# Half of the last but one chunk's up projection in the last stick-breaking stage, and its down projection beside the last latent attention

### Which function is being tuned?

```python
h = rmsnorm(x, g_mix); p = h @ w_in          # q, k, v of stick-breaking heads, latents of the others
# stick-breaking: 8 heads of 64, 128-query blocks
log_beta = jax.nn.log_sigmoid(z)
log_keep = jnp.where(visible, jax.nn.log_sigmoid(-z), 0.0)
tail = lax.cumsum(log_keep, axis=3, reverse=True) - log_keep
a = jnp.where(visible, jnp.exp(log_beta + tail), 0.0)          # o_sb = a @ v
# latent attention: causal softmax, 8 heads                     # o_mla = softmax(s) @ v
x = x + concat(rmsnorm(o_sb), rmsnorm(o_mla)) @ w_out
u = causal_depthwise_conv(rmsnorm(x, g_ffn) @ w_up)             # width 3
gate, val = u[..., :D_FF], u[..., D_FF:]                        # D_FF = 2816
x = x + (jax.nn.silu(gate) * val) @ w_down
return rmsnorm(x, g_final)
```

### What was edited?

The first 11 of the 22 up-projection columns of chunk 6 go from the latent stage of chunk 7 to the end of the list woven into the stick-breaking stage of chunk 7. The other 11 stay in the latent stage, followed there by the 16 `dn` steps of chunk 6, which the tail no longer has. In the tail the final norm of chunk 6 and the reload come between the steps of chunk 7's output norm.

```diff
     def y_tail():
 
         p, d = NU - 1, NU - 2
-        st = [("dn", d, 0), ("qo", p, 0), ("dn", d, 1), ("qo", p, 1), ("on", p, 0), ("dn", d, 2), ("on", p, 1), ("otr", p, 0), ("dn", d, 3), ("qo", p, 2),
-              ("otr", p, 1), ("dn", d, 4), ("on", p, 2), ("qo", p, 3), ("dn", d, 5), ("on", p, 3), ("otr", p, 2), ("dn", d, 6), ("otr", p, 3)]
-        st += [("dn", d, i) for i in range(7, 14)]
-        st += [("qe", d, 0), ("dn", d, 14), ("en", d, 0), ("xl", p, 0), ("qe", d, 1), ("dn", d, 15), ("en", d, 1), ("xl", p, 1), ("qe", d, 2),
-               ("en", d, 2), ("xl", p, 2), ("qe", d, 3), ("en", d, 3), ("xl", p, 3)]
+        st = [("qo", p, 0), ("qo", p, 1), ("on", p, 0), ("qe", d, 0), ("otr", p, 0), ("on", p, 1), ("en", d, 0), ("xl", p, 0), ("qo", p, 2),
+              ("otr", p, 1), ("on", p, 2), ("qe", d, 1), ("otr", p, 2), ("qo", p, 3), ("en", d, 1), ("xl", p, 1), ("on", p, 3), ("qe", d, 2),
+              ("otr", p, 3), ("en", d, 2), ("xl", p, 2), ("qe", d, 3), ("en", d, 3), ("xl", p, 3)]
         st += [("op", p, i) for i in range(5)]
...
-        ORDER += woven(x_sb(u), dense)
-        ORDER += woven(x_ml(u), y_up(u - 1) if u >= 1 else [])
+        half = y_up(u - 1)
+        half = half.index(("ug", u - 1, NJ // 2)) if u == NU - 1 else 0
+        ORDER += woven(x_sb(u), dense + y_up(u - 1)[:half])
+        ORDER += woven(x_ml(u), y_up(u - 1)[half:] + [("dn", u - 1, k) for k in range(16 if u == NU - 1 else 0)] if u >= 1 else [])
```

### What did one profiled run look like?

How to read it: one execution, slowest core, us unless ns; L and a number is a source line. 1 busy time by engine, 2 the same in 40 slices (tenths; PEclk the granted TensorE clock), 3 DMA queues, 4 the chain that set the end, 5 groups by cost and what they waited for, 6 DMA issues and landing times.

```text
span 2740.7 us, 64711 instructions; the slowest of 8 cores (2728.6 to 2740.7 us)
## 1 busy us (share of the span) xinstructions
PE 2244.9 (82%) x17568; PEld 1400.0 (51%) x17568; DVE 1506.2 (55%) x3120; ACT 1818.5 (66%) x4040; POOL 308.6 (11%) x671
## 2 busy tenths in 40 slices
PE   4354567888998889888998889898899887898696
PEld 3232344465645664565556664465554454545445
DVE  4321334854585458745776467753566534575383
ACT  3243454577676876778777877788777888785252
POOL 2110010210021002200121002200012100011020
PEclk9677689999999999999999999999999998999798
DMA  7849557444444444244444335333244133243452
GB/s 160 191 100 147 105 99 207 127 128 149 142 136 112 163 137 137 84 128 154 148 133 116 120 111 174 109 115 106 95 132 130 47 115 118 82 127 99 141 151 87
DMA packets 125108, 346.71 MB, mean 127 GB/s; under 512 B 12800, under 2 KB 45312, under 8 KB 124288
## 3 DMA queue, kind: packets, MB, share of 16 engines
q1 hardware_dynamic: 120928, 317.55, 37.0%
q0 software_dynamic: 3840, 25.04, 7.0%
HBM read 324.12 MB, written 60.75 MB: 140 GB/s over the span
## 4 chain that ended last, share of the span: by engine, by line
PE 51%; DVE 13%; issue 12%; ACT 11%; DMA 7%; POOL 2%; SPq 1%; DVEq 1%; ACTq 1%; another core or an unknown queue 1%; POOLq 0%
PE pb L830 11%; PE pb L820 10%; DVE arena L1248 4%; DVE arena L1249 3%; PE pb L809 3%; PE pb L656 3%; PE pb L764 3%; PE pb L671 3%; PE pb L674 3%; PE pb L703 3%; POOL arena L1327 2%; ACT arena L898 2%; ACT arena L1002 2%; DMA arena<-x 2%; PE pb L723 2%
## 5 line engine op out<-in xcount | busy, mean ns | idle before, releaser
L820 PE MATMUL pb<-arena 128*128 128x512 bf16 x2816 | 662.2, 380 | 22.4 <-DVE arena L1249 19.3
L820 PEld LDWEIGHTS pb<-arena 128*128 128x128 bf16 x2816 | 258.5, 98 | 315.1 <-issue 46.0
L888 ACT ACTIVATE arena<-pb 128x512 bf16<-128x512 f32 (+3 forms) x640 | 345.8, 540 | 77.9 <-PE pb L687 74.9
L907 ACT ACTIVATE arena<-pb 128x512 bf16<-128x512 f32 (+3 forms) x640 | 313.3, 537 | 124.8 <-PE pb L723 63.2
L1037 DVE TENSOR_TENSOR arena<-arena 128x512 bf16<-128x512 bf16 (+8 forms) x1146 | 319.9, 295 | 131.2 <-PE pb L674 36.2
L1002 ACT ACTIVATE arena<-pb,arena 128x512 f32<-128x512 f32 x352 | 274.8, 781 | 176.6 <-POOL arena L1327 165.2
L879 ACT ACTIVATE arena<-pb 128x512 f32<-128x512 f32 (+3 forms) x640 | 344.0, 537 | 55.7 <-PE pb L659 36.0
L898 ACT ACTIVATE arena<-arena 128x512 bf16<-128x512 f32 (+3 forms) x640 | 368.5, 576 | 15.1 <-DVE arena L1037 12.8
L656 PE MATMUL pb<-arena 128*128 128x512 bf16 (+3 forms) x640 | 227.9, 357 | 174.8 <-ACT arena L888 163.4
L1327 POOL TENSOR_TENSOR arena<-arena 128x512 bf16<-128x512 f32 x176 | 192.0, 1091 | 1492.2 <-DVE arena L1259 1335.2
L830 PE MATMUL pb<-arena 128*128 128x256 bf16 x2816 | 336.4, 279 | 25.6 <-POOL arena L1327 22.4
(11 more groups left out here) (102 smaller groups left out, 2852.9 us busy)
## 6 DMA issues: line engine op xcount, KB each, us to landing
arena<-b_up SPq DMA_DIRECT2D x176, 512.0 KB, 4.1
arena<-b_dn SPq DMA_DIRECT2D x64, 512.0 KB, 4.4
arena<-x SPq DMA_DIRECT2D x60, 512.0 KB, 6.9
arena<-b_in SPq DMA_DIRECT2D x42, 512.0 KB, 4.9
out<-arena SPq DMA_DIRECT2D x32, 512.0 KB, 4.3
arena<-b_out SPq DMA_DIRECT2D x28, 512.0 KB, 6.2
arena<-b_dn SPq DMA_DIRECT2D x32, 384.0 KB, 5.2
b_up<-w_up POOLq DMA_DIRECT2D x22, 512.0 KB, 23.8
```

The lines of the kernel that those rows point to most:

```text
L820: ins = pe.matmul(p[:], lhsT=wu[:, kc, part * 128:(part + 1) * 128], rhs=hF[:, kc, :], start=(kc == 0), stop=(kc == 7))
L888: act.activation(out=a_sb[k % 4][:, 0:n], in_=p[:, 0:n], func=AF.Exp).then_inc(freed((u, "c", s3)))
L907: act.activation(out=a_sb[k % 4][:, 0:n], in_=p[:, 0:n], func=AF.Exp, scale=MLA_SCALE).then_inc(freed((u, "mz", s1)))
```

### How fast was the old version?

| | |
|---|---|
| Time, median of 3 runs | 2744.68 us (2738.93 to 2745.49) |
| Profiled execution: time, span of its slowest core | 2742.47 us, 2740.7 us (core 5; all cores 2728.6 to 2740.7) |
| Busy over the span | TensorE 82%, ScalarE 66%, VectorE 55%, GpSimd 11% |
| Stick-breaking stage of chunk 6 | 1755 to 2005 us of the span |
| Latent stage of chunk 6 | 2005 to 2137 us |
| Stick-breaking stage of chunk 7 | 2139 to 2361 us |
| Latent stage of chunk 7 | 2363 to 2503 us |
| Tail: down projection of chunk 6 | 2503 to 2547 us |
| Tail: final norm of chunk 6, reload, output projection of chunk 7 | 2547 to 2597 us |
| Tail: up projection of chunk 7 | 2597 to 2689 us |
| Tail: down projection and final norm of chunk 7 | 2689 to 2741 us |

### What was expected?

ScalarE was taken as the nearest limit of the last stick-breaking stage, TensorE as the bound of the last latent stage. 56 - 5 - 37 = 14 us slower gave about 2758 us, range 2738 to 2776 (8 in 10).

### Faster or slower?

The edit cost 0.6% of the run time.

| | before | after |
|---|---|---|
| Time, median of 4 runs each, same chip | 2742.85 us (2738.93 to 2745.49) | 2758.89 us (2755.94 to 2762.52) |
| Ratio | | 1.006, 95% interval 1.004 to 1.008 |
| Profiled execution: span of its slowest core | 2740.7 us (core 5) | 2758.8 us (core 4) |
| ScalarE busy over the span | 1818.5 us | 1843.8 us |

The change makes the kernel 0.6% slower, 16.0 us by the medians.

A forecast was written before the change was run, and what follows sets the result against it.

The forecast's parts named there:

- the stick-breaking stage: Last stick-breaking stage, chunk 7: 86 pieces take 168 us, the other 42 about 110; sum 278 us, 56 us more.
- That the gate's tanh would swap tables among the stick-breaking pieces: Last stick-breaking stage: each moved tanh between Ln pieces needs a table load, the next Ln another, 1.28 us each.
- Their number: Table loads added in the last stick-breaking stage: 22 for 11 tanh, 28 us of ScalarE.
- The moved work itself: Last stick-breaking stage: 11 columns add 39 us TensorE, 23 us ScalarE; without swap cost the stage grows by 28 us.
- The latent stage: Last latent stage: 39 us of columns go, 40 us of down projection come, waits shift; 5 us less.
- The tail: After the last latent stage: without the 40 us down projection, norms start some 7 us in; chain ends about 37 us sooner.
- The rival: Last stick-breaking stage: no swaps per column, or hidden in ScalarE idle time; grows 28 us, kernel about 2731 us; faster: 0.12.

### Why was the prediction right, and which of its terms were off?

The main cause: 18 loads of ScalarE's function tables, which the moved columns force in the last stick-breaking stage. They cost 24.8 us, more than the whole loss. The forecast was 14 us slower, 2758 us; measured was 16 us slower, 2758.9 us. That the two times lie 1 us apart is luck: the stick-breaking stage was forecast 4 us too long and the tail's gain 1 us too small, the latent stage 7 us too short, and the sum started from a median 2 us above the later one.

- **That the gate's tanh would swap tables among the stick-breaking pieces: right.** The latent stage uses `Exp` and tanh, the stick-breaking pieces `Exp` and `Ln`, and before, the tables were swapped once a stage. After, there are 9 more loads at the tanh and 9 more at the `Ln`, 1.283 us each in the trace. With `Exp` in place of tanh in the ten moved gates (which changes their values and nothing else) the loads were gone, the stage fell from 275.6 to 250.8 us, and the kernel took 2731.5 us, 0.9962 of the time before. With nine one-element tanh put into the kernel before, and nothing moved, the same stage grew from 223.6 to 248.4 us and the kernel took 2765.5 us, 1.0078 of before. Taken out, the swaps are worth 24.8 us; put in, 24.8 with about 1 us for the nine tanh themselves.
- **Their number: 22 forecast, 18 found.** The list is cut at the up step of the twelfth column, and a column's gate comes after the next column's up step: ten gates, not eleven, lie in the stage, and the last comes behind the last `Ln`. Each load cost 1.38 us, not 1.28, which made up a part; in all the 28 us forecast was 3 us too much.
- **The moved work itself: 28 us forecast, 27.2 measured** (223.6 to 250.8 us with the swaps gone). The forecast took the pace of the same stage of the chunk before, 1.95 us a piece, for the denser first 86 pieces. After, 93 pieces took 182.4 us, 1.96 each. In the rest, with the swaps in, ScalarE was at its limit, as forecast, busy 97% of the time: 35 pieces took 93.2 us, 2.66 each, where the forecast had 42 in about 110, 2.62 each.
- **The latent stage: 5 us less forecast, 2.4 more measured; this step was wrong.** It exchanged 11 columns for the down projection about evenly: TensorE's busy time in the stage went from 129.3 to 127.1 us. The wait at its start shrank by less than 3 us: in the first 20 us TensorE was idle 4.1 us before and 1.4 after. But the wait for the last gate, moved in from the tail, was undersized: ahead of the first down-projection step TensorE stood idle 3.27 and 3.15 us, the first until an `Exp` behind that gate in ScalarE's order, the second until the gate itself. From 2485 to 2490 us it worked 0.69 of 5 us, and the clock granted there was 0.56; the first down-projection step then took 3.92 us, the next 2.40. Of TensorE's two levels, 1.2 and 2.4 GHz, 0.56 is near the lower: the engine had been all but idle just before.
- **The tail: 37 us less forecast, 38.1 measured, by errors that cancel.** The first final norm of chunk 6 started 14 us after the last latent `Exp`, not about 7, as `Ln`, its table load and chunk 7's own norms came first. But from there to the last x it took 27 us, not 32, and not by one store and reload after another as before: the waits run through chunk 7's output norm to the third final norm at 2579.5, and only then through stores and the last reload. The forecast also counted the tail before from 2503 us, 5.4 us after the last `Exp`, and had nothing for what follows the last x, which grew from 161.5 to 164.0 us; the cause of that is not shown.
- **The rival, that the tables are not swapped for each column, or that the swaps hide in ScalarE's idle time, and the kernel takes about 2731 us, had the right price** (2731.5 us with the swaps gone) and the wrong condition: the tables were swapped, and idle time of ScalarE hid none of the loads. The stage had 28.8 us of it before, and as much with nine swaps put in; in the stretch that held them it was 7 us, with or without them.

The trade as a whole: the down projection moved alone, with all columns left where they were, cost the latent stage 41.2 us and gave back 38.8 in the tail (2742.8 us, ratio 1.0005). So a gain had to come from columns that leave the latent stage, and the 11 that left cost 52 us where they went: 27 for the work, 25 for the tables. 27 against the tail's 38 is a gain; 52 is a loss.

On the tables, the Trainium skill, page "ScalarE: Activation LUTs", section "Table sets: the hidden batching unit", lists tanh with `exp`, and `exp` with `ln` in another set, and advises to batch calls by set. The trace agrees: an `Exp` behind a tanh needs no load, stick-breaking pieces with no tanh between them run `Exp` and `Ln` without one, and there are two for each of the nine tanh between `Ln`.

### What carries over to other kernels?

Before work is woven into another stage, list the ScalarE functions of both: here each tanh between two `Ln` cost two loads, about 2.8 us, and a per-engine sum of the moved work alone misses them. Idle time of an engine in a stage of short dependent pieces need not be room for more work on that engine: here 28.8 us of it stayed as it was while 18 loads were added. And work moved off an exposed tail gains only what the stage that takes it can hide; here a TensorE-bound stage grew by 41.2 us for a down projection that the tail gave back at 38.8.

### What did the runs show of the hardware that was not expected?

- A table load costs little beyond the length that the trace shows: with the swaps taken out the stage was 24.8 us shorter, 1.38 us for each of 18 loads, and each load's record is 1.283 us long. The trace shows the load starting 0.02 us behind the end of the instruction before it, and the next one 0.01 us behind the load; two of ScalarE's instructions otherwise overlap by about 0.1 us (after a tanh of 0.63 us, the `Exp` starts 0.54 us from the tanh's start). The Trainium skill, page "ScalarE: Activation LUTs", section "What ACT_TABLE_LOAD costs", gives 1283 ns for the load, with which the trace agrees, and a drain of about 1380 ns beside it, 2.66 us for every switch; here the measurement differs, and it decides.
- Swaps on ScalarE also lowered TensorE's granted clock: over the second stretch of the stick-breaking stage it was 0.89 before, and 0.82 with only the nine tanh added. TensorE was busy there 49.1 of 62.4 us, and 56.2 of 84.9 with as many matmuls (400 and 399). The same held on all eight cores, at 0.80 to 0.82.
